# Merge, projection, choice and experts of an encoder layer in one block, with the prompt's merge behind the sample's tiles

## The edit

`phase_merge`, `phase_route` and `phase_experts` become one `phase_tail` with one block, so that no engine waits for the others between them. Buffers are laid at fixed places that overlap in time, and PSUM is eight shared banks. Within that block:

- The merge covers the sample alone, 16 units of 512 columns. The split of `w_out` is done on ScalarE and VectorE in the course of the merge.
- The prompt's merge (eight groups of channels, 256 columns for both mixers in one bank) is issued on TensorE behind the sample's eight tiles, with its own loads of the mixers' outputs, weights and gates, and its weights' low parts on GpSimd from the third on. The weights of the two mixers' products are so loaded and split a second time.
- The prompt's two tiles are projected after it, while VectorE chooses for the sample. The prompt's own choice comes behind the sample's indices.
- The first two pieces of expert weights are split as soon as the sample's indices are out; pieces 2 and 3 get their low parts on GpSimd. The gather for the sample's first expert no longer waits for the prompt's indices, and the prompt's first rows are turned behind the sample's first block of products.
- `w_ada` of the second gate has one buffer in place of two.

The core of the diff:

```diff
@@ TensorE: before, phase_merge and phase_route @@
-            for u in range(NU):
-                n, b = divmod(u, 3)
-                o, m = BLKS[b]
...
-            pe.wait_ge(t.s_next, 32)
-            pe.wait_ge(s["split"], 1)
-            for k in range(NS_T):
-                out(k)
...
-            out(NS_T)
-            turn(NS_T - 2)
-            route(NS_T - 3)
-            turn(NS_T - 1)
-            free(NS_T + 1)
-            out_half(NS_T + 1, 0)
-            route(NS_T - 2)
-            route(NS_T - 1)
-            out_half(NS_T + 1, 1).then_inc(s["o"], 1)
@@ TensorE: after, phase_tail @@
+            def prompt_merge(n):
+                if n in (0, 1):
+                    pe.wait_ge(s["wplowd"], n + 1)
+                else:
+                    pe.wait_ge(s["wplowp"], n - 1)
+                if n == 0:
+                    pe.wait_ge(s["yplow"], 1)
+                    pe.wait_ge(s["scaled"], NS_T - 1)
+                if n >= 2:
+                    pe.wait_ge(s["pp"], n - 1)
+                for z in range(2):
+                    for c in range(HEADS):
+                        mm = split_products(pe, bank[n % 2][:, z * NPROMPT:(z + 1) * NPROMPT], wp_high[n % NWP][:, z, c],
+                                            wp_low[n % NWP][:, z, c], yp_high[:, 1 - z, c], yp_low[:, 1 - z, c],
+                                            c == 0, c == HEADS - 1)
+                mm.then_inc(s["pm"], 1)
+            for u in range(NU):
+                merge(u)
+            pe.wait_ge(s_next, 32)
+            pe.wait_ge(s_wolow, KC)
             for k in range(NS_T):
                 out(k)
...
+            prompt_merge(0)
             turn(NS_T - 2)
             route(NS_T - 3)
+            prompt_merge(1)
+            prompt_merge(2)
+            route(NS_T - 2)
             turn(NS_T - 1)
+            prompt_merge(3)
             route(NS_T - 1)
+            prompt_merge(4)
+            prompt_merge(5)
             pe.wait_ge(s["aff"], 1)
...
             mm.then_inc(s["at"], 1)
+            prompt_merge(6)
+            prompt_merge(7)
+            pe.wait_ge(s["scaled"], NS_T)
+            for h in range(2):
+                pe.wait_ge(s["ph"], h + 1)
+                pe.wait_ge(s["pl"], h + 1)
+                for hf in range(2):
+                    mm = out_part(NS_T, hf, 4 * h, 4 * h + 4)
+            mm.then_inc(s["o"], 1)
+            pe.wait_ge(s["pp"], KC)
+            out_part(NS_T + 1, 0)
+            out_part(NS_T + 1, 1).then_inc(s["o"], 1)
             pe.wait_ge(s["f"], 1)
...
+            turn(NS_T)
+            route(NS_T)
+            turn(NS_T + 1)
+            turn_x(0, 0)
+            route(NS_T + 1)
+            turn_x(0, 1)
+            pe.wait_ge(s["affp"], 1)
...
+            gate_up(0, 0)
+            gate_up(0, 1)
+            pe.wait_ge(s["fp"], 1)
...
+            gate_up(0, 2)
+            pe.wait_ge(s["icolsp"], 1)
...
+            gate_up(0, 3)
+            turn_x(0, 2)
+            gate_up_prompt(0)
@@ ScalarE @@
-            high(0)
-            for c in range(KC):
-                act.activation(t.w_out_high[:, c], t.w_out_raw[:, c], ACT.Copy).then_inc(s["wohigh"], 1)
+            for n in range(2, KC):
+                out_weights_high(n - 2)
+                branch_high(n)
+            out_weights_high(KC - 2)
+            out_weights_high(KC - 1)
+            high(0)
             high(1)
...
+                if k == 6:
...
+                    act.activation(yp_high[:], yp_raw[:], ACT.Copy).then_inc(s["yphigh"], 1)
+                    for n in range(NWP):
+                        prompt_weights_high(n)
             norm(NS_T - 1)
+            prompt_weights_high(4)
+            modulate(NS_T - 2)
+            modulate(NS_T - 1)
+            prompt_weights_high(5)
@@ VectorE @@
-            dve.wait_ge(t.s_next, 32)
-            low(0)
-            for c in range(KC):
-                dve.wait_ge(s["wohigh"], c + 1)
-                dve.tensor_tensor(t.w_out_low[:, c], t.w_out_raw[:, c], t.w_out_high[:, c], ALU.subtract).then_inc(s["wolow"], 1)
+            for n in range(1, KC):
+                parts(2 * n)
+                if n + 1 < KC:
+                    out_weights_low(n - 1)
+                    branch_low(n + 1)
...
+                parts(2 * n + 1)
...
+            dve.tensor_scalar(t.idx_s[:], place_s[:], float(HALF), None, ALU.add).then_inc(s["idxs"], 1)
+            piece_low(0)
+            piece_low(1)
+            variance(1, NS_T + 1)
+            modulate(NS_T + 1)
+            x_rows(0, 0)
...
+            for r in range(ROUNDS_P):
                 chosen(aff_p, best_p, found_p, r)
@@ GpSimd @@
+            gather(rows_s, t.idx_s, 0, s_rows_first, t.xn_dram[0:NSAMPLE])
...
+            piece_low(2)
+            for k in range(2):
+                pool.wait_ge(s_nd[k], 16 * len(range(k, NT, 2)))
+            pool.wait_ge(s["t"], 2 * NT)
+            piece_low(3)
+            pool.wait_ge(s["idxp"], 1)
+            gather(rows_p, t.idx_p, 0, s_rows)
```

More of the change, by code:

```diff
@@ L1555, in weight_pieces, with place @@
+def place(nc, at, *specs):
+    with ExitStack() as s:
+        if at > 0:
+            s.enter_context(nc.sbuf_tensor(f"gap_{specs[0][0]}", [P, int(256 * at)], F32))
+        return [s.enter_context(nc.sbuf_tensor(n, shape, kind)) for n, shape, kind in specs]
 def weight_pieces():
@@ L1630, in phase_route @@
         s_x1d, s_nd = [sem(f"x1d{i}") for i in range(3)], [sem(f"nd{i}") for i in range(2)]
-        s_wa = [sem(f"wa{i}") for i in range(2)]
-        w_ada = t.w_ada[0][:, 5 * D:6 * D].rearrange("(p i k) n -> i p k n", i=PER, k=2)
-        xs = [t.x_prompt[0], t.x_sample[0]]
+        s_wa = sem("wa")
+        s_wp = [sem(f"wp{i}") for i in range(NWP)]
+        s_sigp = [sem(f"sigp{i}") for i in range(2)]
+        s_high, s_low, s_lowp, s_used = sem("high"), sem("low"), sem("lowp"), sem("used")
@@ new lines, in phase_tail, with split_done @@
+        w_out_v = t.w_out[0].rearrange("(c p) n -> c p n", p=P)
+        w_ada = t.w_ada[0][:, 5 * D:6 * D].rearrange("(p i k) n -> i p k n", i=PER, k=2)
+        xin = [t.x_prompt[0], t.x_sample[0]]
+        first_d = {b: k for k, (kind, b, i) in enumerate(PIECES_W) if kind == "d" and i == 0}
+        first_gu = {b: k for k, (kind, b, i) in enumerate(PIECES_W) if kind == "gu" and i == 0}
+        POOL_LOW = (2, 3)
+        def split_done(eng, k):
+            if k in POOL_LOW:
+                eng.wait_ge(s_lowp, POOL_LOW.index(k) + 1)
+            else:
+                eng.wait_ge(s_low, k + 1 - len([p for p in POOL_LOW if p < k]))
@@ L1635, in rows, with x_round, has_x @@
+        def x_round(b):
+            return b // FB_N + 1, b % FB_N - 1
+        def has_x(b):
+            return b < NBLK and b % FB_N >= 1 and b // FB_N + 1 < NE
         def rows(tl):
@@ new lines, in load_rows, with store_tile @@
+            def load_rows(tl):
+                if tl >= NS_T:
+                    sp.wait_ge(s["pm"], KC)
+                elif tl >= 3:
+                    sp.wait_ge(s["x1"], tl - 2)
+                else:
+                    sp.wait_ge(s_mm, NU)
+                sp.dma_start(x[:, tl % 3], rows(tl)).then_inc(s_x[tl % 3], 16)
+            def store_tile(tl):
+                sp.wait_ge(s["x1"], tl + 1)
+                sp.dma_start(t.x1_dram[tl * P:(tl + 1) * P], x1[:, tl % 3]).then_inc(s_x1d[tl % 3], 16)
@@ new lines, in _ @@
+            for u in range(NR):
+                load_sig(u)
+            load_branch(sp, t, 1, 1)
+            for c in range(KC):
+                sp.dma_start(w_out_raw[:, c], w_out_v[c]).then_inc(s_wo, 16)
+            sp.dma_start(gate[:], t.gates_dram[0].unsqueeze(0).to_broadcast([P, 2, D])).then_inc(s_next, 16)
+            sp.dma_start(w_r[:], t.w_router[0].rearrange("(c p) n -> p c n", p=P)).then_inc(s_next, 16)
+            for u in range(NR, NU):
+                load_sig(u)
+                if u % 2 == 1 and u // 2 + 1 < KC:
+                    sp.wait_ge(s_mm, u - 1)
+                    load_branch(sp, t, u // 2 + 1, (u // 2 + 1) % 2)
@@ L1651, in _ @@
+            for tl in range(3):
+                load_rows(tl)
             sp.wait_ge(s["zero"], 1)
@@ new lines, in _ @@
+            for tl in range(NS_T - 1):
+                if 3 <= tl + 2 < NS_T:
+                    load_rows(tl + 2)
+                store_tile(tl)
+                store_normed(tl)
+                if tl == 4:
+                    sp.wait_ge(s["mhigh"], NS_T)
+                    sp.wait_ge(s["mlow"], NS_T)
+                    for m in range(2):
+                        sp.dma_start(yp_raw[:, m], t.yT_dram[m].rearrange("h p n -> p h n")[:, :, NSAMPLE:NTOK]).then_inc(s["yp"], 16)
+                    for n in range(2):
+                        load_prompt_weights(n)
+                    for n in range(2):
+                        load_prompt_sig(n)
+                    sp.wait_ge(s["m"], PER)
+                    for n in range(2, NWP):
+                        load_prompt_weights(n)
```

(171 more changed lines are left out.)

1015 lines of the change are left out of this document (452 added, 563 removed).

## The program it belongs to

```python
    merged = sigmoid(za) * (y_ret @ w_br_ret) + sigmoid(zb) * (y_hg @ w_br_hg)
    x = x + ga1 * rms_norm(merged @ w_out, g_post1)
    h2 = rms_norm(x, g_pre2) * (1.0 + sc2) + sh2
    x = x + ga2 * rms_norm(expert_choice_ffn(h2, w_router, w_gate, w_up, w_down), g_post2)

def expert_choice_ffn(h, w_router, w_gate, w_up, w_down):      # 16 experts
    aff = softmax(t @ w_router)
    gate, idx = top_k(aff.T, cap)                              # cap: 32 of the prompt, 128 of the sample
    xe = t[idx]
    ye = (silu(xe @ w_gate) * (xe @ w_up)) @ w_down            # 1024 -> 2048 -> 1024
    ye = ye * gate[..., None]
    out = zeros_like(t).at[idx].add(ye)
```

## The kernel as it stood

| | before |
|---|---|
| median of 3 runs (lowest, highest) | 2843.82 us (2843.31, 2843.89) |
| the profiled execution's own time | 2843.36 us |
| its span in the profile | 2841.4 us |
| TensorE busy | 2655.7 us, 93% |
| VectorE busy | 1770.3 us, 62% |
| ScalarE busy | 1338.3 us, 47% |
| GpSimd busy | 301.7 us, 11% |
| mean granted TensorE clock | 0.971 |

### One profiled run, no edit

One profiled execution on the slowest core, in us unless ns is written; L12 is line 12 of the kernel. 1 busy time (PEld: TensorE's weight loads), 2 busy tenths in 40 slices (PEclk: granted clock), 3 DMA queues, 4 the chain that ended last, 5 costly groups with the idle time before them and its releaser, 6 DMA issues. The chain is left out here.

```text
span 2841.4 us, 48334 instructions
## 1 busy us (share of the span) xinstructions
PE 2655.7 (93%) x20554; PEld 2139.2 (75%) x20554; DVE 1770.3 (62%) x2140; ACT 1338.3 (47%) x1424; POOL 301.7 (11%) x246
## 2 busy tenths in 40 slices
PE   5999999999999998984999999999999999999993
PEld 2798888888888787873777777777777777777772
DVE  4575766757500053547777777777777777767775
ACT  5444535445211111453555555555555565555552
POOL 2010010101000021220011101110111101110110
PEclk8999999999999999996999999999999999999996
DMA  9211011111142165462888878888888888888886
GB/s 354 74 31 52 24 34 49 31 52 30 49 153 94 68 205 187 135 230 65 295 292 299 284 279 290 291 291 291 297 291 299 283 286 286 290 298 286 285 289 231
DMA packets 285510, 564.79 MB, mean 199 GB/s; under 512 B 24480, under 2 KB 90864, under 8 KB 285040
## 3 DMA queue, kind: packets, MB, share of 16 engines
q1 hardware_dynamic: 273216, 540.60, 53.9%
q0 software_dynamic: 7680, 20.98, 3.2%
q10 hardware_dynamic: 4400, 0.13, 0.1%
HBM read 514.44 MB, written 47.20 MB: 198 GB/s over the span
## 5 line engine op out<-in xcount | busy, mean ns | idle before, releaser
L2315 DVE TENSOR_TENSOR we_low<-ring,we_high 128x2048 fp32r<-128x2048 f32 x384 | 877.9, 2291 | 368.5 <-ACT we_high L2264 368.5
L2264 ACT ACTIVATE we_high<-ring 128x2048 fp32r<-128x2048 f32 x384 | 734.2, 1913 | 443.8 <-PE ps_ey L2236 279.8
L1335 PE MATMUL ps_a<-h_high,w_high 128*128 128x512 f32 (+1 forms) x696 | 252.7, 363 | 5.3 <-ACT pair L855 5.3
L1337 PE MATMUL ps_a<-h_high,w_low 128*128 128x512 f32 (+1 forms) x696 | 247.2, 355 | 0.0
L1336 PE MATMUL ps_a<-h_low,w_high 128*128 128x512 f32 (+1 forms) x696 | 247.2, 355 | 0.0
L2203 PE MATMUL ps_ep<-ring,xp 128*32 128x256 f32 x4096 | 234.3, 380 | 0.0
L2234 PE MATMUL ps_ey<-we_high,hidT_high 128*128 128x512 f32 x512 | 206.6, 403 | 0.0
L2178 PE MATMUL ps_eg<-we_high,xs_high 128*128 128x512 f32 x512 | 206.0, 402 | 0.3 <-DVE xs_low L2339 0.3
L2203 PEld LDWEIGHTS ps_ep<-ring,xp 128*32 128x32 f32 x4096 | 126.5, 110 | 99.5 <-issue 22.5
L2180 PE MATMUL ps_eu<-we_high,xs_high 128*128 128x512 f32 x512 | 200.2, 391 | 0.0
L2183 PE MATMUL ps_eu<-we_high,xs_low 128*128 128x512 f32 x512 | 200.2, 391 | 0.0
(11 more groups left out here) (324 smaller groups left out, 4975.1 us busy)
## 6 DMA issues: line engine op xcount, KB each, us to landing
ring<-in_w_gate SPq DMA_DIRECT2D x256, 512.0 KB, 10.2
ring<-in_w_up SPq DMA_DIRECT2D x256, 512.0 KB, 11.3
ring<-in_w_down SPq DMA_DIRECT2D x256, 512.0 KB, 5.8
w_raw<-in_w_in SPq DMA_DIRECT2D x52, 512.0 KB, 4.1
w_ring<-in_w_ada SPq DMA_DIRECT2D x20, 1024.0 KB, 8.8
sig_dram<-sig SPq DMA_DIRECT2D x15, 640.0 KB, 5.5
sig_g<-sig_dram SPq DMA_DIRECT2D x16, 512.0 KB, 4.0
yT_dram<-pair SPq DMA_DIRECT2D x8, 640.0 KB, 5.5
```

The lines of the kernel that those rows point to most:

```text
L1335: pe.matmul(out, w_high, x_high, start=start, stop=False)
L1337: return pe.matmul(out, w_low, x_high, start=False, stop=stop)
L2264: act.activation(w_high[:, s % SPLIT], t.ring[:, s % RAW], ACT.Copy).then_inc(s_high, 1)
L2315: dve.tensor_tensor(w_low[:, s % SPLIT], t.ring[:, s % RAW], w_high[:, s % SPLIT], ALU.subtract).then_inc(s_low, 1)
```

## Timing with the edit

Faster: a run takes 0.66% less time than it did.

| | before | after |
|---|---|---|
| median | 2843.86 us (2843.31 to 2846.33, 4 runs) | 2825.38 us (2824.70 to 2827.38, 4 runs) |
| ratio | | 0.9934, 95% interval 0.9917 to 0.9952 |
| span of the profiled execution | 2841.4 us | 2822.5 us |
| its own time | 2843.36 us | 2824.70 us |
| mean granted clock | 0.971 | 0.975 |

The change makes the kernel 18.5 us faster. Forecast were 2808 us, 35.8 us less than before, with a range of 2797 to 2823 us.

A forecast was written before the change was run, and what follows sets the result against it. TensorE was taken to bound the kernel except in two holes between the last gate product and about 1340 us. Gains 11.7 + 2.5 + 23 + 1 = 38 us, less about 2, gave 2808 us, 8 in 10 between 2797 and 2823.

The forecast's parts named there:

- the two large terms: Two TensorE holes: output-weight split moved into the merge, 11.7 + 2.5 us; prompt's merge off the sample's path, 23 us.
- The split of the output weights in the merge: Between merge and first tile: TensorE's 11.7 us wait goes, plus an estimated 2.5 us for products at low clock.
- The prompt's merge out of the sample's path: Eight 256-column merge units of 2.88 us, 23 us, move behind the sample's tiles, where TensorE idled during the choice.
- New waits before the choice: Deduction of about 2 us from the summed gains, for new waits on prompt weights.
- The third term: Barriers go, first expert pieces split beside the choice; against late prompt rows and VectorE/GpSimd work: 0 to 6 us gained, 1 mid.
- what the choice gains should reach the end: Expert blocks behind the two holes stay as they were, so time gained at the choice should shorten the whole kernel.
- TensorE's 46 us of prompt work: Prompt merge and two prompt tiles on TensorE, 46 us of products, would fit around the sample's choice, if barely.
- The strongest way to the slow side: Prompt's merge waits, TensorE at half clock: 46 us become 92, ending behind the choice; first block stalled too, 2855 us; slower 0.04.

## Afterwards

### Why the prediction was wrong

The forecast was 2808 us, between 2797 and 2823, and the time 2825.38 us: half the gain. It had the two large terms right and missed at the third.

**The main cause.** The gain at the sample's indices, 33.7 us, reached the end only as 18.7, because 15.0 us were lost in the first expert block, between these indices and the prompt's SiLU (the activation on the block's products for the prompt): 53.2 us in place of 38.2. The end hangs on that SiLU. In ten kernels it lay 1495.2 to 1495.9 us behind it, however early the sample's SiLU came, since the splits of the next weight pieces stand behind the prompt's on ScalarE.

About half of the loss, 7.9 us, is the prompt's SiLU falling behind the sample's (11.5 us in place of 3.6). The change had put the prompt's choice behind the sample's indices (its own indices come 35.6 us after them, 5.2 before), and so it had put the prompt's rows last in the block on TensorE, and behind a weight piece on VectorE. TensorE waited 5.0 us for them, and the products behind the wait took 5.79 us in place of 3.66. With fixed prompt rows in place of the chosen ones, read ahead of the prompt's choice, the gap was 3.6 us again and the kernel took 2819.0 us, 6.4 less. With the chosen rows only moved ahead of that weight piece it took 2820.71 us, 4.7 less.

The other half, 7.1 us, is that the sample's SiLU itself comes later behind the sample's indices: GpSimd's subtractions held VectorE back and delayed the block's first product, and behind that delay hid a stop of TensorE for the prompt's choice, which stands in the middle of the block. With either taken away alone this SiLU came 41.4 us behind the sample's indices (41.7 in the changed kernel, 34.6 before), with both 33.9.

**The split of the output weights in the merge: right.** The prediction took away the 11.7 us wait and 2.5 us of slow products, 14.2 us. With the split alone put back behind the merge the kernel took 2840.58 us, 15.2 us more, with a wait of 11.8 us and the clock at 0.69.

**The prompt's merge out of the sample's path: right.** It was put at 23 us. The last sample tile was projected 37.8 us earlier, and 37.8 less 15.2 leaves 22.6. Of these, 1.5 us lie ahead of the merge, whose first product ran at 996.07 us in place of 997.55; among the traces of the changed kernel and its variants that time varies by 3 us. The merge itself, from its first product to its last, took 89.9 us in place of 114.2, 24.2 less. That TensorE's 46 us of prompt work would fit around the choice was right too: the choice took 51.0 us after and 50.6 before, and TensorE waited 7.3 us for its end. No run moved this part alone.

**New waits before the choice: short in size, and not the waits named.** 2 us were taken off for waits on the prompt's weights; from the last sample tile to the choice it took 31.0 us in place of 27.4, so 3.6. In that stretch TensorE waited 4.7 us for the normalized rows of a sample tile, 1.2 before, and its mean clock was 0.78 in place of 1.00. No run changed this alone.

**The third term: the step that failed.** "I take 0 to 6 us gained, 1 us in the middle" stood for the barriers and the early pieces, against the prompt's late rows and the work on GpSimd. It was 15.0 us lost. With it fell "what the choice gains should reach the end". The costs had been named and not laid in a row. Laid on the trace, VectorE has between the two sets of indices: two weight pieces (4.49 us), two idle stretches for the prompt's last tile (3.47 and 3.57 us), the first rows and their two stretched instructions (4.49 and 4.66 us), and the prompt's four rounds (6.2 us). Nor does the end hang on when the block's first product starts: with the two pieces' low parts on VectorE in place of GpSimd the product started 6.6 us earlier and the time was 2824.61 us, the same.

**GpSimd's hold on VectorE: a real effect that another wait covers.** Two of VectorE's 128x512 instructions took 4.49 and 4.66 us beside GpSimd's subtractions of 4.50 us, and 0.69 without. With the subtractions moved to VectorE, which costs it 4.49 us, nothing was gained, neither with the chosen prompt rows nor with fixed ones (2818.58 against 2819.0 us): TensorE stood 3.4 and 4.3 us for the end of the prompt's choice instead. In a pair of kernels where TensorE took the prompt's part behind the sample's block, and so did not stop there, it showed: 2830.19 us with GpSimd and 2825.29 without. The page "SBUF — State Buffer" of the Trainium skill, section "Who interferes with whom", says that a VectorE instruction with two inputs in SBUF contends with a GpSimd instruction that reads SBUF, and that the order of issue decides which of the two blocks. The trace agrees: GpSimd's subtraction ran from 1287.37 to 1291.87 us, in its usual 4.50 us, and VectorE's addition, begun at 1287.94, ended at 1292.43.

**What stays open.** With fixed prompt rows the prompt's SiLU came after 46.1 us (53.2 without), so 7.1 of the 15.0 us went. The other 7.2 to 7.9 us are the late SiLU of the sample. In the kernel with fixed rows and the pieces on VectorE they are TensorE's stop of 4.35 us at the prompt's choice within its first block and the slower products behind it. The kernel with hold and stop both away brought the sample's SiLU back to 33.9 us, but there the prompt's part stood behind the next block's first half, and the time was 2825.29 us. No run took hold and stop away with the rows fixed, so that the whole 15.0 us would come back is not shown. The strongest way to the slow side, TensorE's prompt work running past the choice at half clock, didn't come about.

### What to carry to other kernels

When work of one group is moved out of another's way, ask which of the two the next stage waits for last, and follow that one to the end: here the sample's indices gained 33.7 us, the prompt's 3.3, and the splits queued behind the prompt's SiLU on ScalarE made all wait for the prompt. A stall that is seen in a trace, even one that an edit removes at once, is worth only what lies behind it: taking away 8 us of hold on VectorE gave nothing because the next wait on the same path took its place. Two waits that cover each other have to be taken away together before either is judged: here each alone moved the sample's SiLU by 0.3 us, and both by 7.8. An anchor late in the trace with a constant distance to the end (1495.2 to 1495.9 us in ten kernels) shows at a glance what a change must bring forward.

### What the runs showed of the hardware

While GpSimd holds it back, VectorE isn't idle in the profile: the instruction is long. These are VectorE's instructions beside a GpSimd subtraction that ran from 1224.87 to 1227.29 us, in the changed kernel:

```profile
1225.81 0.69 DVE L2384 TENSOR_TENSOR part_p<-sig_p,bank 128x512 f32<-128x512 f32 x1 [1.00 <-PE bank L1337]
1226.42 1.95 DVE L2466 TENSOR_TENSOR m_low<-mergedP,m_high 128x1024 fp32r<-128x1024 f32 x1
```

The product with one input in PSUM ran at its usual 0.69 us; the subtraction with both inputs in SBUF took 1.95 us in place of 1.2. One instruction with a single input tile in SBUF was long too. This line stands just ahead of the sample's indices, beside a GpSimd product that ran from 1270.93 to 1273.29 us; in the kernel before, without GpSimd beside it, the same instruction took 0.17 us:

```profile
1271.35 1.97 DVE L2496 TENSOR_SCALAR place_s<-place_s 128x16 f32<-128x16 f32 x1 [0.43 <-issue]
```

It ended at 1273.32, right behind GpSimd's. That GpSimd held it is read from this, no run tested it; it stands on the sample's path, and 1.8 us of the choice's 51.0 are there.

TensorE came back from a stop of 4.35 us with 0.63 us a product in the profile, against 0.39 at full clock, for 5 us (granted clock 0.50 from 1308 to 1313 us, 1.00 from 1314 on). The prompt's 64 products took 5.79 us behind a wait of 5.03 us and 3.66 us behind one of 1.63.
